# Joining the last own blocks on VectorE and gathering delta's first solved blocks earlier, in an eight-core encoder step

## The chip, the cores and the metric

The kernel runs on all eight cores of one Trainium2 chip. Each core runs the same program on its own inputs and shares nothing with the others but the memory. The time is the device time of the slowest core, in microseconds (us). A row of a trace is of core 1, the slowest one, unless its group says otherwise, and its times count from that core's first instruction.

## What is computed

One step of a one-layer streaming encoder: a first SwiGLU feed-forward stage, a mixing stage with two branches in parallel (sparse attention, and a gated delta rule with a short convolution in front of it), a gated merge of the branches, and a second feed-forward stage. Cut to what matters here:

```python
p = h @ w_in                      # one wide projection: q, k, v, convolution channels, z, merge gates
xc = concat([qb, kb, vb])         # 1536 channels; w_in's own-token columns: q (4 heads), z, gate_a, gate_b
yc = silu(sum(xpad[:, j:j + t] * conv_w[j] for j in range(4)))
q, k = l2norm(q) * DK ** -0.5, l2norm(k)
# per chunk of the delta rule, unit lower triangular system:
lower = where(strict, (k_beta @ k.T) * decay, 0)
sol = triangular_solve(eye + lower, [v * beta, k_beta * exp(gc)])
x = x + (sig(ga) * yA + sig(gb) * yB) @ w_out
```

## The kernel before, in words

A core owns 128 prompt tokens and 16 sample tokens (144 columns, `NOWN`), and for keys and values it computes all 1040 tokens. Every weight matrix is split on the chip into a high and a low part: ScalarE casts the raw block to the high part, VectorE or GpSimd subtracts it to get the low one, and TensorE multiplies with both. A weight block is 128 x 1024 numbers (512 KB).

**Mixing** (`select_and_project`). TensorE goes through 28 weight blocks in the order of `ORDER`: for i = 0 to 7 one key/value block "kv i" (all tokens, about 11.6 us) and two own blocks 2i and 2i + 1 (own tokens, about 2 us each), then the own blocks 16 to 19. Blocks 0 to 3 are the query channels of the convolution, 4 to 7 are z, 8 to 19 are gates. Around TensorE, in each of the eight stages:

- ScalarE casts high parts (`split`, L1127), copies the kv product out of PSUM (`keep_channels`), multiplies the channel with its four taps (`multiply`, L1156 and L1157), copies own products out of PSUM (`keep_own`, L1164) and applies Silu to the convolved channel (L1168).
- GpSimd makes the low part of the kv block (L1096), adds the four tap products (three adds of 128 x 1040, L1245) and joins the two halves of an own product (`add_own`, L1259). An add starts when ScalarE's product of that tap is there; the next stage's taps wait for these adds.
- VectorE picks the largest scores (L1290, L1295), then makes the low parts of the two own blocks of the next stage (L1096), and in the stages 4, 5 and 6 it also runs the convolution of the queries (`convolve_queries`: tap 0 as TENSOR_SCALAR at L1312, the others as SCALAR_TENSOR_TENSOR at L1315, eight instructions a tap).
- SyncE's queue loads weight block n as soon as the low part of block n - 3 is made.

In the last stage GpSimd puts the joins of the own blocks 14, 15 and 16 between its three adds, and 17 to 19 behind them; ScalarE copies each of these blocks out of PSUM ahead of that. TensorE may start own block j when block j - 3 has been copied, as there are three banks. The queries get their Silu (L1218) and Square (L1220) on ScalarE after block 19 has been copied; TensorE sums the squares (L1396, L1397), ScalarE copies the sums (L1222, L1223), and mixing ends for all engines at a common barrier. The attention stage follows.

**Delta** (`delta`). The first tile's triangle `low` is made by TensorE, ScalarE and VectorE (`gaps`, `exps`, `lower`); ScalarE's queue stores it to memory (L2396), SyncE's queue gathers its diagonal blocks of 16 x 16 back (`to_blocks`, L1874), GpSimd inverts these (`solve`, from L2508 on), and SyncE's queue stores and loads the result (L1880, L1890) that VectorE expands (L2227) for the first product of the main loop (`z_level`, L1984). The same loop runs for nine tiles, and a merge and the second feed-forward stage follow. Beside this front, four own gate blocks that mixing left over are multiplied (`gates_left`): their raw weights are loaded by `early.load` (L163) for the blocks -4 to -1. SyncE's queue takes its issues in this order: masks, the sample's state, a gain vector, the four loads, then the gather of tile 0, which first waits until the store of that tile's triangle has landed. VectorE starts the stage with four small instructions, two at L2305 and two at L2308, that prepare planes for later.

Of the kernel before, what the change touches and what calls it, by code (L numbers as in the profile page):

```python
# [24 lines left out]
ALU = mybir.AluOpType  # L25
# [1006 lines left out]
def select_and_project(nc, const, hT, weights, scores, plane_in, conv_w, state_conv, convT, convq, z, gates, sums, tail, hT_own_d,  # L1032
# [12 lines left out]
    with Scope(nc, "sp_") as s:  # L1045
# [22 lines left out]
            "q_state", "q_conv", "q_silu", "q_squared", "q_summed"))  # L1068
        old_part = padded[:, PAD:]
# [52 lines left out]
        def _(act):  # L1122
# [61 lines left out]
            for i in range(NKV - 1):  # L1184
# [11 lines left out]
                split(3 * i + HI + 2)  # L1196
                silu_and_square(i)
# [5 lines left out]
            keep_own(2 * i)  # L1203
            multiply(i, 1)
            split(n + 2)
            keep_own(2 * i + 1)
            multiply(i, 2)
            multiply(i, 3)
            for j in range(LAST, NOWN_BLOCKS):
                n = at_of["own", j]  # L1210
                keep_own(j)
                if n + HI < len(order):
                    split(n + HI)
                if j == LAST + 1:
                    silu_and_square(NKV - 1)
                if j == NOWN_BLOCKS - 1:
                    act.wait_ge(q_conv, CONV_W * 2 * HB)
                    nc.scalar.activation(convq[:, :, 0:NOWN], convq[:, :, 0:NOWN], ACT.Silu).then_inc(q_silu, 1)  # L1218
                    act.wait_ge(q_silu, 1)
                    nc.scalar.activation(q_square, convq[:, :, 0:NOWN], ACT.Square).then_inc(q_squared, 1)  # L1220
# [5 lines left out]
        def _(pool):  # L1226
# [4 lines left out]
            def convolve(i):  # L1231
# [9 lines left out]
                for j, product in ((1, square), (2, third), (3, square)):  # L1241
# [4 lines left out]
                    if i == NKV - 1:  # L1246
                        add_own(LAST - 3 + j)
# [30 lines left out]
            for j in range(LAST + 1, NOWN_BLOCKS):  # L1278
                add_own(j)

        @block.vector
        def _(dve):
# [20 lines left out]
            def convolve_queries(j):  # L1303
# [3 lines left out]
                steps = 2 * HB * j  # L1307
                for h in range(HB):
                    for a, b, w in ((0, 0, P), (P, Q_RUN, SEQ_S)):
                        dst, src, tap = convq[:, h, a:a + w], q_padded[:, h, b + j:b + j + w], taps[:, h, j:j + 1]  # L1310
                        if j == 0:
                            nc.vector.tensor_scalar(dst, src, tap, None, ALU.mult).then_inc(q_conv, 1)  # L1312
                        else:
                            dve.wait_ge(q_conv, steps - 2 * HB + 1)
                            nc.vector.scalar_tensor_tensor(out=dst, in0=src, scalar=tap, in1=dst, op0=ALU.mult,  # L1315
                                                           op1=ALU.add).then_inc(q_conv, 1)
                        steps += 1
# [6 lines left out]
            taps_beside = {NKV - 4: (0, 1), NKV - 3: (2,), NKV - 2: (3,)}  # L1324
# [8 lines left out]
            for j in range(LAST, LAST + 3):  # L1333
                split(j)
# [3 lines left out]
            for j in range(LAST + 3, NOWN_BLOCKS):  # L1338
                split(j)

# [3 lines left out]
            take(sample, 1)  # L1344
            for row in (own, sample):
# [6 lines left out]
        def _(pe):  # L1352
# [21 lines left out]
            def project_own_block(j):  # L1374
                n = at_of["own", j]
                wait_split(pe, n)
                if j >= 3:
# [403 lines left out]
def delta(nc, const, decays, inv_norm, convT, convq, z, state_in_d, delta_norm, bT, new_state, new_state_s, state_stored,  # L1781
# [6 lines left out]
    with Scope(nc, "dl_") as s:  # L1788
# [76 lines left out]
        def _(sp):  # L1865
# [291 lines left out]
        def _(dve):  # L2157
# [146 lines left out]
            for i, plane in enumerate((UPTO, UPTO_S)):  # L2304
                ins = nc.vector.tensor_scalar(bar[:, i, :], const.rest[:, plane, :], -1.0, -FILL, ALU.add, ALU.mult)  # L2305
            ins.then_inc(barred, 1)
            for i, plane in enumerate((DOWN_S, UPTO_S)):
                nc.vector.tensor_copy(triangles[:, i], const.rest[:, plane, :]).then_inc(triangles_kept, 1)  # L2308
            dve.wait_ge(barred, 1)
# [7 lines left out]
            for m in range(AHEAD):  # L2317
# [4 lines left out]
                lower(m)  # L2322
            for j in range(LEFT):
# [731 lines left out]
```

## Time and profile before

| what | value |
|---|---|
| three runs before | 1462.64, 1463.05, 1587.62 us; median 1463.05 |
| the profiled execution | 1461.32 us |
| its span on the slowest core (core 1) | 1459.5 us, first to last instruction |
| TensorE busy on core 1 | 1359.9 us, 93% of the span |
| VectorE, ScalarE, GpSimd busy | 916.1, 488.7, 259.5 us |

The profiled execution's time is 1.8 us longer than its longest span; these 1.8 us lie around the first and the last instruction. Mixing runs from about 889 to 1052 us, attention to 1100, delta to 1278, and merge and second feed-forward to the end.

### The profile page before, as it was taken

The page shows a single profiled execution, that of the slowest core. Times are in us where ns is not written, and L with a number is a line of the kernel's source. Part 1 is how long each engine was busy: PE and PEld are TensorE (multiplying, and loading weights), DVE is VectorE, ACT ScalarE, POOL GpSimd, SP SyncE. Part 2 cuts the span into 40 slices and gives each one's busy share as a digit, 9 for nine tenths or more (in the row PEclk, how much of TensorE's full clock was granted, in tenths as well). Part 3 has the DMA queues.
Part 4 walks back from the last instruction along what each step waited for, and adds up shares of the span by engine and source line. Part 5 has one row for each costly group of instructions (what it writes and reads, how often), then busy time and mean ns, then how long its engine had stood idle before and what let it go on. Part 6 is the DMA issues. An engine that isn't in the chain of part 4 may idle for free. (4 is left out here: it accounts for less than half of the span.)

```text
span 1459.5 us, 22262 instructions; the slowest of 8 cores (1452.8 to 1459.5 us)
## 1 busy us (share of the span) xinstructions
PE 1359.9 (93%) x8519; PEld 1264.6 (87%) x8519; DVE 916.1 (63%) x1612; ACT 488.7 (33%) x870; POOL 259.5 (18%) x436
## 2 busy tenths in 40 slices
PE   5999999999999999999999978998796798889997
PEld 5999999999999999999997867998676788889996
DVE  5455555555555555555545546899544687688876
ACT  5411121111111111111114334776563223356655
POOL 0000000000000000000001001777504676313220
PEclk9999999999999999999999999999898899999999
DMA  6211111111111111111001043222204212257773
GB/s 205 88 44 44 44 44 44 44 44 44 44 44 44 44 44 44 45 54 64 27 1 63 1 153 101 78 87 87 66 2 127 85 27 55 84 186 247 250 250 117
DMA packets 55354, 115.53 MB, mean 79 GB/s; under 512 B 19385, under 2 KB 25529, under 8 KB 54994
## 3 DMA queue, kind: packets, MB, share of 16 engines
q1 hardware_dynamic: 53666, 110.51, 23.3%
q10 hardware_dynamic: 1440, 2.43, 0.4%
q8 instruction: 68, 1.11, 0.3%
q0 software_dynamic: 144, 1.18, 0.3%
q14 instruction: 36, 0.29, 0.1%
HBM read 108.63 MB, written 5.46 MB: 78 GB/s over the span
## 5 line engine op out<-in xcount | busy, mean ns | idle before, releaser
L226 PE MATMUL ffn_p_gate<-ffn_hT,ffn_g_hi 128*128 128x352 f32 (+1 forms) x1056 | 252.8, 323 | 3.0 <-DVE ffn_hT L359 3.0
L226 PE MATMUL ffn_p_up<-ffn_hT,ffn_u_hi 128*128 128x352 f32 (+1 forms) x1056 | 251.4, 321 | 0.0
L587 DVE TENSOR_TENSOR ffn_prod<-ffn_silu,ffn_p_up 128x352 f32<-128x352 f32 (+1 forms) x66 | 34.0, 515 | 297.6 <-ACT ffn_silu L511 297.6
L226 PEld LDWEIGHTS ffn_p_gate<-ffn_hT,ffn_g_hi 128*128 128x128 f32 x1056 | 184.1, 189 | 6.7 <-DVE ffn_hT L359 3.7
L226 PEld LDWEIGHTS ffn_p_up<-ffn_hT,ffn_u_hi 128*128 128x128 f32 x1056 | 182.5, 188 | 0.1
L579 DVE SCALAR_TENSOR_TENSOR o_x<-ffn_p_down,o_x 128x512 f32<-128x512 f32 x280 | 179.6, 684 | 0.7
L226 PE MATMUL ffn_p_gate<-ffn_hT,ffn_g_lo 128*128 128x352 f32 (+1 forms) x528 | 169.8, 322 | 0.0
L226 PE MATMUL ffn_p_up<-ffn_hT,ffn_u_lo 128*128 128x352 f32 (+1 forms) x528 | 169.2, 320 | 0.0
L511 ACT ACTIVATE ffn_silu<-ffn_p_gate 128x352 f32<-128x352 f32 (+1 forms) x66 | 30.4, 461 | 388.7 <-PE ffn_p_up L226 388.7
L763 POOL MEMSET mx_small<- 128x12 f32 x1 | 0.1, 108 | 776.7 <-POOLq L124 776.7
L226 PE MATMUL ffn_p_down<-o_d_hi,o_a_hi 128*128 128x512 f32 x320 | 126.6, 396 | 0.0
L226 PE MATMUL ffn_p_down<-o_d_lo,o_a_hi 128*128 128x512 f32 x320 | 126.6, 396 | 0.0
L226 PE MATMUL ffn_p_down<-o_d_hi,o_a_lo 128*128 128x512 f32 x320 | 126.3, 395 | 0.0
L226 PEld LDWEIGHTS ffn_p_gate<-ffn_hT,ffn_g_lo 128*128 128x128 f32 x528 | 99.7, 189 | 0.0
L226 PEld LDWEIGHTS ffn_p_up<-ffn_hT,ffn_u_lo 128*128 128x128 f32 x528 | 99.3, 188 | 0.0
L226 PE MATMUL sp_p_kv<-h_hT,sp_w_hi 128*128 128x352 f32 (+1 forms) x384 | 93.5, 327 | 5.7 <-DVE sp_w_lo L1096 4.7
L249 PE MATMUL mf_p<-mf_h_hl,ea_w_hi 128*128 128x288 f32 x352 | 91.6, 341 | 1.1 <-DVE mf_h_hl L2748 1.1
L193 DVE TENSOR_TENSOR ea_w_lo<-ea_raw,ea_w_hi 128x1024 fp32r<-128x1024 f32 x60 | 79.6, 1329 | 15.9 <-ACT ea_w_hi L2657 10.2
L504 ACT CAST o_d_hi<-ffn_raw_d 128x1024 fp32r<-128x1024 f32 x22 | 23.1, 1051 | 173.9 <-PE ffn_p_down L689 173.9
L249 PE MATMUL mf_p<-mf_h_hl,ea_w_lo 128*128 128x144 f32 x352 | 76.6, 238 | 0.0
L226 PEld LDWEIGHTS sp_p_kv<-h_hT,sp_w_hi 128*128 128x128 f32 x384 | 67.4, 192 | 6.5 <-DVE sp_w_lo L1096 5.2
L226 PEld LDWEIGHTS ffn_p_down<-o_d_hi,o_a_lo 128*128 128x128 f32 x320 | 60.1, 188 | 14.5
(425 smaller groups left out, 2904.5 us busy)
## 6 DMA issues: line engine op xcount, KB each, us to landing
ea_raw<-in_w_last SPq DMA_DIRECT2D x60, 512.0 KB, 5.0
qk_w_mix<-in_w_mix SPq DMA_DIRECT2D x34, 512.0 KB, 4.0
ffn_raw_g<-in_ffn_gate SPq DMA_DIRECT2D x22, 512.0 KB, 6.0
ffn_raw_u<-in_ffn_up SPq DMA_DIRECT2D x22, 512.0 KB, 6.8
ffn_raw_d<-in_ffn_down SPq DMA_DIRECT2D x22, 512.0 KB, 5.0
mf_raw_d<-in_ffn_down SPq DMA_DIRECT2D x44, 256.0 KB, 5.5
o_x<-in_x SPq DMA_DIRECT2D x7, 512.0 KB, 12.2
lower_d<-dl_low ACTq DMA_DIRECT2D x9, 256.0 KB, 2.1
```

The lines of the kernel that those rows point to most:

```text
L193: pool_or_vector.tensor_tensor(self.w_lo[:, b % self.slots], early.raw[:, b % early.slots], self.w_hi[:, b % self.slots].bitcast(F32), ALU ...
L226: mm = nc.tensor.matmul(out, stationary(k)[a], moving(k)[b], start=(start and at == 0 and i == 0), stop=(stop and 3 * at + i == n - 1))
L249: mm = nc.tensor.matmul(bank[:, 0:n], part, moving[:, 0:n], start=(start and i == 0), stop=(stop and i == 1))
L504: nc.scalar.copy(d_hi[:, n % 2], raw_d[:]).then_inc(dn_hi, 1)
L511: nc.scalar.activation(silu[:, u % 2, 0:width(g)], p_gate[u % 2][:, 0:width(g)], ACT.Silu).then_inc(silu_done, 1)
L579: nc.vector.scalar_tensor_tensor(out=xs, in0=bank[0:rows(t), :], scalar=0.5, in1=xs, op0=ALU.mult, op1=ALU.add).then_inc(added, 1)
L587: nc.vector.tensor_tensor(prod[:, u % 2, 0:width(g)], silu[:, u % 2, 0:width(g)], p_up[u % 2][:, 0:width(g)], ALU.mult).then_inc(prod_done, 1)
L763: nc.gpsimd.memset(small[:, NTP, :], 0.0).then_inc(cleared, 1)
```

## The change

In mixing:

- The own blocks 14 to 19 are no longer copied by ScalarE and joined by GpSimd. VectorE joins them straight out of PSUM, one TENSOR_REDUCE each (`join_own`), and TensorE waits for that instead of the copy when it takes a bank again.
- Tap 0 of the query convolution moves from VectorE to ScalarE: eight instructions at the end of stage 3.
- VectorE's one free turn on the sample's scores (MAX8 and MATCH_REPLACE8 of 16 x 280) moves ahead of the low part of block 16; the low parts of 16 to 19 alternate with the joins of 14 to 17.
- ScalarE applies Silu to the queries ahead of the last tap of stage 7, and Square right behind the last channel's Silu.

In delta:

- SyncE's queue issues loads -4 and -3, the gather of tile 0, loads -2 and -1, and then masks, state and gain.
- VectorE's four small instructions run behind the first `lower`.

```diff
@@ ScalarE, mixing
+                if i == NKV - 5:
+                    act.wait_ge(own_added, HB)
+                    act.wait_ge(q_state, 1)
+                    for h in range(HB):
+                        for a, b, w in ((0, 0, P), (P, Q_RUN, SEQ_S)):
+                            nc.scalar.activation(convq[:, h, a:a + w], q_padded[:, h, b:b + w], ACT.Copy,
+                                                 scale=taps[:, h, 0:1]).then_inc(q_first, 1)
                 silu_and_square(i)
...
             split(n + 1)
-            keep_own(2 * i)
             multiply(i, 1)
             split(n + 2)
-            keep_own(2 * i + 1)
             multiply(i, 2)
+            act.wait_ge(q_conv, ADDS * 2 * HB)
+            nc.scalar.activation(convq[:, :, 0:NOWN], convq[:, :, 0:NOWN], ACT.Silu).then_inc(q_silu, 1)
             multiply(i, 3)
-            for j in range(LAST, NOWN_BLOCKS):
...
+            silu_and_square(i)
+            act.wait_ge(q_silu, 1)
+            nc.scalar.activation(q_square, convq[:, :, 0:NOWN], ACT.Square).then_inc(q_squared, 1)
@@ GpSimd, mixing
-                    if i == NKV - 1:
-                        add_own(LAST - 3 + j)
...
-            for j in range(LAST + 1, NOWN_BLOCKS):
-                add_own(j)
@@ VectorE, mixing
-            taps_beside = {NKV - 4: (0, 1), NKV - 3: (2,), NKV - 2: (3,)}
+            taps_beside = {NKV - 4: (1,), NKV - 3: (2,), NKV - 2: (3,)}
...
-            for j in range(LAST, LAST + 3):
-                split(j)
+            def join_own(j):
+                dve.wait_ge(own_done, j + 1)
+                nc.vector.tensor_reduce(gates[:, j - 2 * HB], p_own[j % 3][:, :, 0:NOWN].rearrange("p a t -> p t a"), AX.X,
+                                        ALU.add).then_inc(own_joined, 1)
             for turn in range(TOPK_S // 8 - (NKV - 1)):
                 find(sample, 1)
                 take(sample, 1)
-            for j in range(LAST + 3, NOWN_BLOCKS):
-                split(j)
+            for j in range(JOINED, NOWN_BLOCKS - 2):
+                split(j + 2)
+                join_own(j)
             find(sample, 1)
...
             take(sample, 1)
+            for j in range(NOWN_BLOCKS - 2, NOWN_BLOCKS):
+                join_own(j)
@@ TensorE, mixing
-                if j >= 3:
+                if j >= 3 + JOINED:
+                    pe.wait_ge(own_joined, j - 2 - JOINED)
+                elif j >= 3:
                     pe.wait_ge(own_copied, j - 2)
@@ SyncE, delta
+            for b in range(-LEFT, 2 - LEFT):
+                early.load(sp, b)
+            to_blocks(0)
+            for b in range(2 - LEFT, early.slots - LEFT):
+                early.load(sp, b)
             sp.dma_start(masks[:], masks_in).then_inc(masks_kept, 16)
...
-            early.load(sp, -LEFT)
-            for b in range(1 - LEFT, early.slots - LEFT):
-                early.load(sp, b)
-            to_blocks(0)
@@ VectorE, delta: the four instructions at L2305 and L2308 become planes()
                 lower(m)
+                if m == 0:
+                    planes()
```

## Rows read from the trace of the kernel before

**Rows 1.** The view of the cores: span and mean granted clock.

```profile
core 1: 1459.5 us, clock 0.974
core 2: 1458.5 us, clock 0.972
```

**Rows 2.** Timeline of TensorE, end of mixing: start, us, what, count, [idle before, releaser].

```profile
1009.10 0.61 PE L239 MATMUL sp_p_own<-h_hT,sp_w_hi 128*128 128x288 f32 x1 [4.17 <-DVE sp_w_lo L1096]
...
1039.64 0.37 PE L239 MATMUL sp_p_own<-h_hT,sp_w_hi 128*128 128x288 f32 x1 [0.99 <-ACT sp_parts L1164]
...
1048.64 0.58 PE L1396 MATMUL sp_p_sum<-const,sp_products 128*128 128x1 f32 x2 [6.81 <-ACT sp_products L1220]
```

**Rows 3.** Busy time by stretch: us, then PE, PEld, DVE, ACT, POOL, PEclk, DMA.

```profile
1008.99:1015.82 6.83, 6.72 (x29) 6.73 (x30) 6.61 (x16) 3.46 (x5) 1.34 (x3) 0.50 0.71 231
```

**Rows 4.** Timeline of TensorE, start of delta and of its main loop.

```profile
1100.15 0.63 PE L1931 MATMUL dl_front<-ident,lt_convT 128*128 128x128 f32 x4 [1.62 <-PEq L124]
1101.23 2.08 PE L1935 MATMUL dl_front<-const,dl_g_cols 128*128 128x128 f32 x8 [0.45 <-POOL dl_g_cols L2486]
...
1136.58 2.05 PE L1984 MATMUL dl_p_z<-dl_Y,dl_low 128*128 128x128 f32 x8 [7.07 <-DVE dl_Y L2227]
```

**Rows 5.** Timeline of GpSimd, start of delta.

```profile
1118.77 0.12 POOL L2508 MEMSET dl_solved<- 32x16 f32 x1 [8.13 <-DMA dl_solved<-lower_d]
```

**Rows 6.** Timeline of SyncE's queue, start of delta.

```profile
1115.56 4.52 SPq L1874 DMA_DIRECT2D dl_solved<-lower_d  x8
```

**Rows 7.** The tile of the stored triangles, 1090 to 1150: landing times of four stores.

```profile
DMA to landing us min/median/max: 2.1/2.7/8.3
```

**Rows 8.** Timeline of VectorE, stages 4 to 7 of mixing.

```profile
989.96 4.16 DVE L1312 TENSOR_SCALAR lt_convq<-sp_q_padded,sp_taps 128x128 f32<-128x128 f32 x8
994.03 1.71 DVE L1315 SCALAR_TENSOR_TENSOR lt_convq<-sp_q_padded,sp_taps,lt_convq 128x128 f32<-128x128 f32 x8
...
1006.90 0.42 DVE L1295 MATCH_REPLACE8 qk_scores<-sp_best,qk_scores 16x280 f32<-16x280 f32 x1
...
1036.05 2.61 DVE L1096 TENSOR_TENSOR sp_w_lo<-qk_w_mix,sp_w_hi 128x1024 fp32r<-128x1024 f32 x1 [0.33 <-ACT sp_w_hi L1127]
```

**Rows 9.** Timeline of ScalarE, stage 3 and the end of mixing.

```profile
971.65 1.07 ACT L1168 ACTIVATE lt_convT<-lt_convT 128x1040 f32<-128x1040 f32 x1 [3.36 <-POOL lt_convT L1245]
...
1044.70 1.07 ACT L1168 ACTIVATE lt_convT<-lt_convT 128x1040 f32<-128x1040 f32 x1 [1.94 <-POOL lt_convT L1245]
...
1047.91 0.68 ACT L1220 ACTIVATE sp_products<-lt_convq 128x576 f32<-128x576 f32 x1
...
1051.42 0.15 ACT L1223 COPY mx_sums<-sp_p_sum 16x4 f32<-16x4 f32 x1
```

**Rows 10.** Timeline of GpSimd, stages 4 to 7 of mixing.

```profile
990.81 2.41 POOL L1096 TENSOR_TENSOR sp_w_lo<-qk_w_mix,sp_w_hi 128x1024 fp32r<-128x1024 f32 x1
...
1005.54 2.37 POOL L1096 TENSOR_TENSOR sp_w_lo<-qk_w_mix,sp_w_hi 128x1024 fp32r<-128x1024 f32 x1
...
1023.65 2.92 POOL L1259 TENSOR_TENSOR tk_gates<-sp_parts 128x144 f32<-128x144 f32 x2
...
1035.16 2.42 POOL L1245 TENSOR_TENSOR lt_convT<-lt_convT,sp_products 128x1040 f32<-128x1040 f32 x1 [3.57 <-ACT sp_products L1157]
...
1042.23 2.43 POOL L1245 TENSOR_TENSOR lt_convT<-lt_convT,sp_products 128x1040 f32<-128x1040 f32 x1
```

**Rows 11.** Instructions of L1315 from 1026 us on: ns min/median/max, first and last start.

```profile
L1315 DVE SCALAR_TENSOR_TENSOR lt_convq<-sp_q_padded,sp_taps,lt_convq x8: 218/279/584, 1026.1 to 1027.9; 128x128 f32<-128x128 f32 x4, 128x16 f32<-128x16 f32 x4
```

**Rows 12.** Groups of instructions, a like join: count | busy us, mean ns | idle.

```profile
L2756 DVE TENSOR_REDUCE mf_p<-mf_p 128x144 f32<-128x288 f32 x8 | 3.7, 460 | 2.8 <-PE mf_p L249 2.8
```

**Rows 13.** Timeline of VectorE, start of delta.

```profile
1103.37 0.69 DVE L2172 TENSOR_TENSOR dl_kdec<-dl_front,mx_c_last 128x512 f32<-128x512 f32 x1
```

**Rows 14.** Core 2: TensorE's first and GpSimd's first solve instruction in delta.

```profile
1101.55 0.66 PE L1931 MATMUL dl_front<-ident,lt_convT 128*128 128x128 f32 x2 [1.62 <-PEq L124]
...
1118.10 0.12 POOL L2508 MEMSET dl_solved<- 32x16 f32 x1 [6.74 <-DMA dl_solved<-lower_d]
```

More of the change, by code:

```diff
@@ L1068, in select_and_project @@
             "q_state", "q_conv", "q_silu", "q_squared", "q_summed"))
+        own_joined, q_first = s.sem("own_joined"), s.sem("q_first")
+        JOINED = LAST - 2
         old_part = padded[:, PAD:]
@@ L1202, in _ @@
             split(n + 1)
-            keep_own(2 * i)
             multiply(i, 1)
             split(n + 2)
-            keep_own(2 * i + 1)
             multiply(i, 2)
+            act.wait_ge(q_conv, ADDS * 2 * HB)
+            nc.scalar.activation(convq[:, :, 0:NOWN], convq[:, :, 0:NOWN], ACT.Silu).then_inc(q_silu, 1)
             multiply(i, 3)
-            for j in range(LAST, NOWN_BLOCKS):
[L1210 to L1220, printed above, removed]
+            silu_and_square(i)
+            act.wait_ge(q_silu, 1)
+            nc.scalar.activation(q_square, convq[:, :, 0:NOWN], ACT.Square).then_inc(q_squared, 1)
             act.wait_ge(q_summed, 1)
@@ L1306, in convolve_queries @@
                 dve.wait_ge(q_state, 1)
-                steps = 2 * HB * j
+                steps = 2 * HB * (j - 1)
                 for h in range(HB):
@@ L1310, in convolve_queries @@
                         dst, src, tap = convq[:, h, a:a + w], q_padded[:, h, b + j:b + j + w], taps[:, h, j:j + 1]
-                        if j == 0:
-                            nc.vector.tensor_scalar(dst, src, tap, None, ALU.mult).then_inc(q_conv, 1)
+                        if j == 1:
+                            dve.wait_ge(q_first, steps + 1)
                         else:
                             dve.wait_ge(q_conv, steps - 2 * HB + 1)
-                            nc.vector.scalar_tensor_tensor(out=dst, in0=src, scalar=tap, in1=dst, op0=ALU.mult,
-                                                           op1=ALU.add).then_inc(q_conv, 1)
+                        nc.vector.scalar_tensor_tensor(out=dst, in0=src, scalar=tap, in1=dst, op0=ALU.mult,
+                                                       op1=ALU.add).then_inc(q_conv, 1)
                         steps += 1
@@ L2302, in step, with planes @@
                     next_state(n - 1)
[L2304 to L2309, printed above, removed]
+            def planes():
+                for i, plane in enumerate((UPTO, UPTO_S)):
+                    ins = nc.vector.tensor_scalar(bar[:, i, :], const.rest[:, plane, :], -1.0, -FILL, ALU.add, ALU.mult)
+                ins.then_inc(barred, 1)
+                for i, plane in enumerate((DOWN_S, UPTO_S)):
+                    nc.vector.tensor_copy(triangles[:, i], const.rest[:, plane, :]).then_inc(triangles_kept, 1)
+                dve.wait_ge(barred, 1)
             def join(out, bank):
```

## The prediction

> **What bounds the kernel now.** I read first the view of the cores, then TensorE's timeline for its idle stretches, and then, for each one, the timeline of the engine that ended it. The cores' spans lie within 1% of each other, core 2 only 1.0 us behind core 1, so a gain has to be there on every core [rows 1]. TensorE carries the span: it works nearly without a break, and what the change can give must come out of its few idle stretches. Near the end of mixing there are three worth the name [rows 2]. Before own block 12 it waits 4.17 us for a low part from VectorE, and right after that its granted clock is 0.50 for 6.83 us, the 1.2 GHz level [rows 3]. Before block 19 it waits 0.99 us for ScalarE's copy. After block 19 it waits 6.81 us for ScalarE's Square. At the start of delta the main loop's first product waits 7.07 us for VectorE's expand [rows 4], and behind that stands a chain: GpSimd sat idle 8.13 us until the gathered blocks landed [rows 5], the gathers were issued at 1115.56 [rows 6], and one of the four stores needed 8.3 us to land where the median is 2.7 [rows 7]. These two ends, of mixing and of delta's front, are what the change touches; attention, the loop and the later stages only move along.
>
> **Mixing, the convolution's tap 0.** VectorE loses eight instructions that took 4.16 us [rows 8]. ScalarE gets eight small ones. A copy of a few columns there takes 0.15, the Square of all four heads 0.68 [rows 9], so the eight lie between 1.2 us (each at 0.15) and 3.3 (the four large ones at 0.68, though each has a quarter of its columns); I allow 2. They run where ScalarE sits idle 3.36 us ahead of its Silu [rows 9], so they cost nothing while they stay below that.
>
> Does VectorE's gain reach TensorE? The 4.16 us were mostly waiting. GpSimd's low part ran from 990.81 to 993.22 [rows 10], and VectorE's next tap ended its eight instructions in 1.71 us when GpSimd had nothing large to do [rows 8]. What happens if tap 1 now meets that same GpSimd instruction? One row bears on it: of the eight instructions of L1315 that began at 1026.14, the longest took 0.58 us against a median of 0.28 [rows 11]. It ended at 1026.72, and GpSimd's joins ended at 1026.57 [rows 10]: it waited for them. So I take it that tap 1 will wait for 993.22 as tap 0 did, and end at about 994.4 instead of 995.74, 1.3 us earlier. If it does not wait, it ends at 991.7, 4.0 us earlier.
>
> The Trainium skill (SBUF — State Buffer, section "SBUF: two separate sides") says that VectorE and GpSimd share one pair of ports under an exclusive lock, which also a VectorE instruction with two SBUF inputs needs against a GpSimd instruction that reads SBUF. By this rule the gain is 1.3 us; by the other reading, that 0.3 us in one instruction is chance, it is 4.0. The trace's one row agrees with the rule.
>
> With 1.3 us, VectorE's selection of stage 5 ends at 1006.0 instead of 1007.32 [rows 8]. GpSimd's low part of the kv block starts at 1005.54 and holds until 1007.91 [rows 10]. VectorE's low part of block 12 started at 1007.8 before, and now waits for that same 1007.91. TensorE's 4.17 us stay, and the low clock behind them. I count zero here; the other reading is a rival below.
>
> **Mixing, the last stage.** From here on ScalarE, GpSimd and VectorE hand the work round. GpSimd's first add stays at 1035.16 and ends at 1037.58 [rows 10]. VectorE's low part of block 19 is behind it as before, until 1038.66 [rows 8]. The second add then runs 2.43 us, to 1041.1, without own joins in between, and the third to 1043.5, or to 1044.1 if VectorE's score masks get in ahead (their price I bound by 0 and the 1.1 us that the low part of block 19 held up GpSimd). Before, the third add ended at 1042.23 + 2.43 = 1044.66. That is 0.6 to 1.2 us, I take 0.9. Behind the third add there were 1051.57 - 1044.66 = 6.9 us: Silu, four joins by way of ScalarE and GpSimd, the queries' Silu, Square, sums, copies. Now the channel's Silu (1.07) is followed by Square, sums and copies, 1051.57 - 1047.91 = 3.7 us as before [rows 9], in all 4.8. The queries' Silu lies ahead of the last tap and costs ScalarE's time, while the second add runs. That is 2.1 us. Sum: 3.0 us earlier, with 2.0 and 4.0 as bounds.
>
> The six joins cost VectorE 0.46 us each by the nearest like row [rows 12], 2.8 us, and the free turn moved ahead of block 16 some 1.1. Both fall where VectorE waits for ScalarE's high parts. If a join took 1.5 us (half of the 2.92 that two joins took on GpSimd [rows 10]) the masks would end some 6 us later and VectorE would close mixing instead of ScalarE; then this part gives nothing. TensorE is not late: own block 19 ends near 1040.4, five microseconds before Square. Two waits are new in queues. ScalarE's wait for the queries' convolution stands ahead of its last tap multiply; VectorE is done with that convolution by 1028, ScalarE is there near 1037. TensorE's wait for a join stands ahead of blocks 17 to 19; joins 14 to 16 are done one to two microseconds before.
>
> **Delta.** VectorE's four small instructions no longer stand ahead of the fade at 1103.37 [rows 13]. The decays' product on TensorE ends only at 1103.31 [rows 4], so the gap that follows the fade can start at 1103.35 instead of 1103.98: 0.6 us (bounds 0 and 1). The store goes out 0.6 earlier, at about 1106.65. How long it needs is the open price: two loads and the own activations (1152 KB) are in flight instead of four loads, masks and state. The bounds are 2.1 and 8.3 us [rows 7]; I take 3.6, nearer to the median 2.7, because some of that traffic stays. So it lands at 1110.3, and the gathers are issued then instead of at 1115.56: 5.3 us. From issue to solve there were 3.2 us [rows 5, 6], and from solve to the loop's first product 1136.58 - 1118.77 = 17.8; both stay. So core 1 gains 5.3 us, with bounds of 0.6 and 6.8.
>
> Loads -2 and -1 and the masks are now behind the store. The two loads are issued by about 1113. With the longest landing here, 8.3 us, they are there at 1121.6, and for two splits, a product and a join of the last block I allow 5 us (an estimate): 1126.6, ahead of the loop's new start at 1131.3. Masks are first needed there too. So they cost nothing, with 4.7 us to spare.
>
> On core 2 the solve began 1118.10 - 1101.55 = 16.6 us after the stage's first instruction [rows 14], against 18.6 on core 1 [rows 4, 5]. Its store was held up less. If both come to 13.3, core 2 gains only 3.2.
>
> **Sum.** Core 1: 1459.5 - 3.0 - 5.3 = 1451.2. Core 2: 1458.5 - 3.0 - 3.2 = 1452.3, now the slowest. With the 1.8 us around the span: 1454.1, so **1454 us**. It is worked out against the profiled execution (1461.3), which lies 1.7 us below the median of the three runs; by the median it would be near 1456.
>
> **Rivals.**
>
> A. Tap 1 doesn't wait for GpSimd, or gets in ahead. VectorE then makes the low part of block 12 about two microseconds earlier, TensorE's 4.17 us shrink to about 1, and the low clock behind them goes. The last stage then starts earlier, until GpSimd's adds or VectorE's selection of stage 6 hold again; from VectorE's 4.0 us less the lost overlap I give it 3 us on top: 1451. For it: only one row of 0.58 us speaks of a wait. Against it: that row ended just behind GpSimd's.
>
> B. The store isn't helped: the own activations alone keep it at 8.3 us. Delta then gives only the 0.6 us: 1461.3 - 3.0 - 0.6 = 1457.7. For it: those 1152 KB are still ahead. Against it: the other stores landed in 2.1 to 2.7.
>
> C. Mixing gives nothing, as VectorE's joins and masks become its end: core 2 then sets the time with 1458.5 - 3.2 + 1.8 = 1457. Against it: 0.46 us a join.
>
> D. Slower: the later weights become the bound of delta's front. Place: loads -2 and -1, behind a store that must land first. Every microsecond that they land after 1126.3 (1131.3 - 5) delays the loop, one for one. To lose also mixing's 3.0 us they would have to land after 1126.3 + 5.3 + 3.0 = 1134.6, 21.6 us after issue; at 24 us the time is about 1464. Against it: no store here needed over 8.3.
>
> **How the numbers follow.** Chances: forecast 0.50, A 0.18, B 0.15, C 0.13, D 0.04. The range must hold A to C with their bounds: 1454.1 less 1.5 (store at 2.1) and less 3 (A) less 1 is 1448; B with mixing's lower bound 2.0, and the 1.7 us between this execution and the median, is about 1460.4. So 1448 to 1460.5; the forecast's own range is 1451 to 1457.5. A change of 2% is 29 us, about what a measurement of this kernel can tell from none. No case comes near that: within 2% 0.98, faster 0.01, slower 0.01.
>
> **What would show it.** Right: own block 12 still waits about 4 us with 1.2 GHz behind it; the sums of squares start near 1045.6 and mixing ends near 1048.5; no copies of own blocks 14 to 19 on ScalarE; the gather is issued some 10 us after delta's first instruction instead of 15.4, and the loop's first product comes about 31 us after it instead of 36.4. Wrong: no stall before block 12 (A); a store of 8 us (B); VectorE the last to reach the barrier (C); a loop that waits for gate products (D).

## The result and the profile after

The changed kernel takes 1453.74 us (median of 4 runs, 1453.62 to 1456.01) against 1462.85 us (median of 4, 1462.11 to 1587.62); the ratio, worked out without the run of 1587.62, is 0.9944, with a 95% interval of 0.9931 to 0.9956. The forecast was 1454 us. On the chips of the experiments some cores showed a mean clock of 0.95 to 0.96 in part of the executions of most kernels, the kernel before among them, so the time of an experiment, and of the kernel before beside it, is given here as the median of the executions in which each of the eight cores had 0.968 or more, and its stages are read from such cores alone; with most of the others counted in, the ratios to the kernel before lie between 0.9886 and 1.0000 and decide nothing at the size of these differences.

The view of the cores (span, mean granted clock):

```profile
core 1: 1451.8 us, clock 0.975
core 2: 1450.2 us, clock 0.975
...
core 5: 1451.5 us, clock 0.973
```

Core 1 lost 7.7 us and core 2 lost 8.3 [rows 1]. TensorE's timeline on core 1, first in mixing, then at the start of delta, at its main loop and inside the loop:

```profile
1010.09 0.61 PE L239 MATMUL sp_p_own<-h_hT,sp_w_hi 128*128 128x288 f32 x1 [4.03 <-DVE sp_w_lo L1098]
...
1038.35 0.40 PE L239 MATMUL sp_p_own<-h_hT,sp_w_hi 128*128 128x288 f32 x1 [0.67 <-DVE sp_w_lo L1098]
...
1044.81 0.58 PE L1399 MATMUL sp_p_sum<-const,sp_products 128*128 128x1 f32 x2 [4.24 <-ACT sp_products L1220]
...
1096.02 0.63 PE L1935 MATMUL dl_front<-ident,lt_convT 128*128 128x128 f32 x4 [1.33 <-PEq L124]
...
1126.74 1.62 PE L1988 MATMUL dl_p_z<-dl_Y,dl_low 128*128 128x128 f32 x6 [7.42 <-DVE dl_Y L2231]
...
1195.63 0.63 PE L1962 MATMUL dl_front<-ident,dl_qhat 128*128 128x128 f32 x4 [1.76 <-ACT dl_vb L2388]
```

Against [rows 2, 4]: the wait before block 12 is still there (4.03 against 4.17 us), the sums of squares start at 1044.81 instead of 1048.64, and the loop's first product comes 30.72 us after delta's first one instead of 36.43. The wait in front of that product is not shorter (7.42 against 7.07): what got shorter is the whole chain, and TensorE idles through its end as before. The last line is new, and it is taken up below.

VectorE's timeline: stage 4, the end of mixing, and one instruction of the loop.

```profile
988.53 6.60 DVE L1311 SCALAR_TENSOR_TENSOR lt_convq<-sp_q_padded,sp_taps,lt_convq 128x128 f32<-128x128 f32 x8
...
1006.84 4.33 DVE L1098 TENSOR_TENSOR sp_w_lo<-qk_w_mix,sp_w_hi 128x1024 fp32r<-128x1024 f32 x2
...
1034.63 0.45 DVE L1331 TENSOR_REDUCE tk_gates<-sp_p_own 128x144 f32<-128x288 f32 x1
...
1043.92 1.23 DVE L1350 TENSOR_TENSOR qk_scores<-qk_scores,sp_padded 128x1024 f32<-128x1024 f32 x1
...
1190.79 2.10 DVE L2168 TENSOR_TENSOR dl_E_up<-dl_gap,dl_bar 128x512 f32<-128x512 f32 x1
```

GpSimd's timeline for the same stretches, with its first solve:

```profile
987.67 3.21 POOL L1245 TENSOR_TENSOR lt_convT<-lt_convT,sp_products 128x1040 f32<-128x1040 f32 x1
...
991.81 2.47 POOL L1098 TENSOR_TENSOR sp_w_lo<-qk_w_mix,sp_w_hi 128x1024 fp32r<-128x1024 f32 x1
...
1006.62 2.33 POOL L1098 TENSOR_TENSOR sp_w_lo<-qk_w_mix,sp_w_hi 128x1024 fp32r<-128x1024 f32 x1
...
1034.79 8.29 POOL L1245 TENSOR_TENSOR lt_convT<-lt_convT,sp_products 128x1040 f32<-128x1040 f32 x3 [2.30 <-ACT sp_products L1159]
...
1108.88 0.12 POOL L2516 MEMSET dl_solved<- 32x16 f32 x1 [3.68 <-DMA dl_solved<-lower_d]
...
1191.30 1.03 POOL L2494 TENSOR_TENSOR dl_g_cols<-mx_g,const 128x512 f32<-128x512 f32 x1
```

VectorE lost tap 0's 4.16 us and got 0.6 us for it: tap 1, which took 1.71 us before and ended at 995.74 [rows 8], now takes 6.60 and ends at 995.13, 0.85 behind GpSimd's low part (991.81 + 2.47 = 994.28). One instruction of it shows how:

```profile
988.53 2.51 DVE L1311 SCALAR_TENSOR_TENSOR lt_convq<-sp_q_padded,sp_taps,lt_convq 128x128 f32<-128x128 f32 x1
```

It ends at 991.04, behind GpSimd's add (987.67 + 3.21 = 990.88), and the like instructions without a neighbour take 0.34. The low part of block 12 then starts beside GpSimd's low part of the key/value block (1006.62 to 1008.95) and TensorE waits for it as before.

ScalarE's timeline: the eight new instructions, and the end of mixing.

```profile
967.78 2.08 ACT L1204 ACTIVATE lt_convq<-sp_q_padded,sp_taps 128x128 f32<-128x128 f32 x8
...
1028.99 1.05 ACT L1129 CAST sp_w_hi<-qk_w_mix 128x1024 fp32r<-128x1024 f32 x1 [4.52 <-DMA qk_w_mix<-in_w_mix]
...
1036.80 0.67 ACT L1216 ACTIVATE lt_convq<-lt_convq 128x576 f32<-128x576 f32 x1
...
1043.11 1.07 ACT L1170 ACTIVATE lt_convT<-lt_convT 128x1040 f32<-128x1040 f32 x1 [4.41 <-POOL lt_convT L1245]
1044.09 0.67 ACT L1220 ACTIVATE sp_products<-lt_convq 128x576 f32<-128x576 f32 x1
...
1047.59 0.15 ACT L1223 COPY mx_sums<-sp_p_sum 16x4 f32<-16x4 f32 x1
```

From the end of the third add (1043.08) to the last copy it is now 4.66 us; before it was 6.9 [rows 9, 10]. VectorE's last instruction of mixing ends at 1045.15, 2.6 us before ScalarE's, so ScalarE still closes the stage.

SyncE's queue, and the landing times of the stored triangles (their view as in [rows 7]):

```profile
1105.24 1.77 SPq L1877 DMA_DIRECT2D dl_solved<-lower_d  x4
```

```profile
L2404 ACTq DMA_DIRECT2D lower_d<-dl_low x4: 326/328/336, 1102.5 to 1139.1; - x4
...
DMA to landing us min/median/max: 2.7/3.7/5.0
```

The first store goes out at 1102.5, and the gather that waits for it at 1105.24: 2.7 us, against 8.3 before [rows 6, 7].

The clock by stretches, for the 6.83 us behind the wait of block 12 (as in [rows 3]) and for a stretch of the loop (columns: us, then PE, PEld, DVE, ACT, POOL, PEclk, DMA share, GB/s):

```profile
1009.98:1016.81 6.83, 6.72 (x35) 6.72 (x36) 6.61 (x16) 4.77 (x7) 2.39 (x4) 0.64 0.71 224
1222.90:1226.70 3.80, 3.66 (x18) 3.66 (x19) 1.26 (x4) 1.58 (x2) 2.86 (x13) 0.55 0.01 4
```

Behind the wait of block 12 the clock is low again, 0.64 in the mean against 0.50, and the wait itself is still there. The second stretch is taken up with the loop, below.

### All cores, by stage

One core of one execution isn't enough here: the stage's start alone lies between 885.0 and 889.6 us on the eight cores of the changed kernel. The table therefore gives means over the cores of each profiled execution (all eight; cores 0 to 5 in e2, e3, e4 and e12), each worked out from marks in that core's trace. "Mixing" runs from its first product to the end of its last sum of squares, "solve" from delta's first product to GpSimd's first solve, "front" from delta's first product to the first of the main loop, "loop" from there to the first product of the merge. The number of executions behind a time stands in brackets.

| kernel | time | mixing | solve | front | loop |
|---|---|---|---|---|---|
| before | 1462.85 (4) | 162.09 | 17.60 | 35.32 | 141.31 |
| changed | 1453.74 (4) | 158.20 | 13.18 | 30.96 | 141.97 |
| e1 mixing part alone | 1458.57 (4) | 158.17 | 17.68 | 35.23 | 142.07 |
| e2 delta part alone | 1457.09 (2) | 161.97 | 13.80 | 31.55 | 141.86 |
| e3 tap 0 on VectorE | 1454.18 (5) | 158.16 | 14.02 | 31.86 | 141.69 |
| e4 tap 1 late | 1454.63 (5) | 158.67 | 13.24 | 30.95 | 142.27 |
| e5 other turns, tap 1 late | 1454.24 (10) | 158.55 | 14.13 | 31.64 | 142.41 |
| e6 other turns | 1453.90 (9) | 158.51 | 13.97 | 31.39 | 141.85 |
| e7 all loads first | 1456.69 (1) | 158.66 | 16.56 | 33.35 | 141.93 |
| e8 small transfers first | 1457.65 (1) | 158.39 | 16.13 | 34.02 | 142.21 |
| e9 channels first | 1451.12 (5) | 156.05 | 13.41 | 30.93 | 142.08 |
| e10 e5 and e9 | 1452.12 (9) | 156.53 | 13.79 | 31.26 | 141.90 |
| e11 changed, again | 1454.19 (4) | 158.30 | 13.25 | 30.98 | 142.32 |
| e12 e9, again | 1452.07 (6) | 156.57 | 13.34 | 30.77 | 142.17 |

The kernel before, on the same chips: 1461.80 beside e1 to e4, 1461.62 beside e5 to e8, 1461.00 beside e9 and e10, 1461.95 beside e11 and e12 (9 to 16 executions each). Counted from its first product, mixing ends 3.9 us earlier, delta's front is 4.4 shorter, attention 0.3; the loop is 0.7 longer.

### The profile page after: what moved, and what is told of

It reads as the page before. It is cut to its first block and busy times, and to the rows that moved or that the text cites. A ratio compares the mean times of both kernels' runs of the same rounds, so it can differ in the third digit from the quotient of the medians.

```text
span 1451.8 us, 22250 instructions; the slowest of 8 cores (1443.1 to 1451.8 us)
## 1 busy us (share of the span) xinstructions
PE 1356.8 (93%) x8519; PEld 1261.4 (87%) x8519; DVE 919.0 (63%) x1610; ACT 488.1 (34%) x872; POOL 256.4 (18%) x430
## 3 DMA queue, kind: packets, MB, share of 16 engines
q10 hardware_dynamic: 1440, 2.43, 0.4%
## 6 DMA issues: line engine op xcount, KB each, us to landing
o_x<-in_x SPq DMA_DIRECT2D x7, 512.0 KB, 13.3
```

## The experiments

**e1 and e2: each part alone.**

e1 is the changed kernel without these lines and with the old order in their place; e2 is the kernel before with them, and without the hunks of mixing.

```diff
+            for b in range(-LEFT, 2 - LEFT):
+                early.load(sp, b)
+            to_blocks(0)
+            for b in range(2 - LEFT, early.slots - LEFT):
+                early.load(sp, b)
...
+                if m == 0:
+                    planes()
```

> The kernel before with the mixing part of the change alone (joins, tap 0 on ScalarE, the order of Silu and Square); delta's front as before. Theory (the two parts don't touch each other): mixing ends 3.5 to 4 us earlier on every core, measured from the stage's first product (before: sums of squares start 159.75 us after it on core 1, with the change 155.88), delta's front stays at 36.4 us on core 1 and 34 to 36 on the others, and the time is 3.5 to 4 us shorter than before, near 1459. Rival 1 (what mixing gives is taken back at delta's front, where the same transfers end at the same time): under 1.5 us. Rival 2 (the mixing part also carries some of delta's gain, as its barrier comes at another moment for the queues): over 5.5 us.

> The kernel before with the delta part alone (order of SyncE's issues, four small instructions of VectorE behind the first triangle); mixing as before. Theory: the first store lands in about 2.7 us instead of up to 8.3, the gather goes out 9 to 10 us after the stage's first product, the loop's first product comes 30.7 to 32.5 us after it on every core (before 34.3 to 36.4), and the time is 3 to 5.5 us shorter than before, near 1458.5. If the loop's later 2 us on cores 1 and 5 of the changed kernel (144.4 and 143.6 against 142.2 and 140.4) belong to the delta part, they show here too and the gain is nearer to 3; if they come from where the two parts together put the loop, the loop takes 140.4 to 142.2 here. Rival: the parts overlap, and this one alone gives over 7 us or under 1.5.

e1 came to 1458.57 us (1457.28 to 1459.06), 3.2 below its own kernel before (1459.28 to 1464.06), with mixing 3.9 shorter and the front as before. e2 came to 1457.09, from two executions only, 4.7 below; its front is 3.8 shorter and mixing unchanged. Together 7.9 us, and e3, which behaves as the changed kernel, gained 7.6 on the same chip. Within this noise the parts add up: mixing is as long in e1 as with both parts (158.17 and 158.20), and delta's front in e2 within 0.6 us (31.55 and 30.96). The loop is no shorter with one part than with both (142.07 in e1, 141.86 in e2, 141.97 changed), so neither part can be named as what makes it longer.

**e3: tap 0 back on VectorE.**

```diff
-            taps_beside = {NKV - 4: (1,), NKV - 3: (2,), NKV - 2: (3,)}
+            taps_beside = {NKV - 4: (0, 1), NKV - 3: (2,), NKV - 2: (3,)}
```

> The changed kernel with tap 0 of the query convolution back on VectorE. Theory (the 4.16 us of tap 0 were waiting for GpSimd's low part, which tap 1 now waits for in its place): no difference from the changed kernel over 1 us: taps 0 and 1 end within 1 us behind the end of GpSimd's low part plus 1.7, own block 12 waits 4 us in both, time 1453 to 1455. Rival (tap 0 really cost VectorE its 4.16 us): the selection of stage 5 ends 3 to 4 us later, own block 12 waits 7 to 8 us instead of 4, time 1457 to 1459.

1454.18 us, mixing 158.16 against 158.20. VectorE's timeline of e3, taps 0 and 1:

```profile
989.62 4.16 DVE L1301 TENSOR_SCALAR lt_convq<-sp_q_padded,sp_taps 128x128 f32<-128x128 f32 x8
993.69 1.72 DVE L1304 SCALAR_TENSOR_TENSOR lt_convq<-sp_q_padded,sp_taps,lt_convq 128x128 f32<-128x128 f32 x8
```

From 989.62 to 995.41 both taps take 5.8 us, against 6.60 for tap 1 alone in the changed kernel. The theory holds: over half of the 4.16 us was a wait (the third of tap 0's eight instructions took 2.51 us, the last five 0.22 to 0.27 each), and without tap 0 it passed on to the next instruction.

**e4: tap 1 away from GpSimd's low part.**

```diff
-            taps_beside = {NKV - 4: (1,), NKV - 3: (2,), NKV - 2: (3,)}
+            taps_beside = {NKV - 3: (1, 2), NKV - 2: (3,)}
```

> The changed kernel with tap 1 moved on VectorE from the end of stage 4 to the end of stage 5, ahead of tap 2; nothing is left out. Theory (VectorE's small instructions with two SBUF inputs can't start while GpSimd's low part runs, so tap 1 costs 6.6 us where it stands, and that is what makes the low part of block 12 late): the selection of stage 5 ends some 6.5 us earlier, own block 12 waits under 1 us, and no stretch at 1.2 GHz follows; tap 1 then waits in stage 5 for GpSimd's low part, the selection of stage 6 ends at about the same time as now, and part of the gain comes back as a wait of up to 2.5 us before own block 14. Net 2 to 4 us faster than the changed kernel, 1450 to 1452. Rival 1 (block 12 waits for ScalarE's high part or its load, not for VectorE): no difference, 1454. Rival 2 (the selection of stage 6 now sets the whole): own block 14 waits 4 us instead of block 12, time 1454 or slower.

TensorE's timeline of e4, core 1; the rows are the starts of the last key/value block and of the own blocks 14 and 19:

```profile
1007.25 0.59 PE L226 MATMUL sp_p_kv<-h_hT,sp_w_hi 128*128 128x352 f32 x2 [0.94 <-POOL sp_w_lo L1098]
1022.94 0.40 PE L239 MATMUL sp_p_own<-h_hT,sp_w_hi 128*128 128x288 f32 x1 [3.98 <-DVE sp_w_lo L1098]
1035.61 0.40 PE L239 MATMUL sp_p_own<-h_hT,sp_w_hi 128*128 128x288 f32 x1 [1.03 <-DVE sp_w_lo L1098]
```

The wait before block 12 is gone on every core and a wait of 4.0 us stands before block 14 instead: rival 2, to the number. Block 12 starts 4.5 us earlier (115.98 against 120.49 us after the stage's first product, means), and mixing ends 0.5 later. VectorE's row in e4 says what taps 1 and 2 together cost now:

```profile
1003.89 6.05 DVE L1311 SCALAR_TENSOR_TENSOR lt_convq<-sp_q_padded,sp_taps,lt_convq 128x128 f32<-128x128 f32 x16
```

The time, 1454.63 us, is no better than the changed kernel's; 1450 to 1452 was expected.

**e5 and e6: less of VectorE's work in front of blocks 12 and 14.** VectorE idles 3.05 and 2.50 us in stage 0 of the changed kernel; two selection turns of 2.66 us each go there. The turns by stage are 7, 5, 5, 5, 4, 4, 2 in e5, which also has tap 1 where e4 put it, and 7, 5, 5, 5, 4, 3, 3 in e6, with tap 1 where the change put it; before they were 5, 5, 5, 5, 4, 4, 4.

```diff
-                select(PER + (i < PER))
+                select(TURNS[i])
```

> The kernel with tap 1 late (as in the run before), and with VectorE's selection turns spread otherwise over the seven stages: 7, 5, 5, 5, 4, 4, 2 instead of 5, 5, 5, 5, 4, 4, 4; the sum of 32 stays and nothing is left out. Theory (VectorE is busy without a break from stage 2 on, and only its sum of work decides where TensorE waits; it idles 3.05 and 2.5 us in stage 0, which two turns of 2.66 us can fill): own block 12 waits under 1 us and own block 14 too; no stretch at 1.2 GHz of over 1 us follows in mixing's stages 4 to 7; sums of squares start 149.5 to 151.5 us after the stage's first product instead of 155.5, and the time is 4 to 6 us below the changed kernel's 1453.7: 1447.5 to 1450. Rival 1 (with VectorE out of the way GpSimd's adds or ScalarE set the same end): sums of squares stay above 154 us, time 1452 to 1454. Rival 2 (two more turns in stage 0 delay block 2 or 3 and TensorE waits there): a wait of 1 to 3 us near 30 us after the stage's start and a gain of 2 to 3 us less.

> The changed kernel with the turns 7, 5, 5, 5, 4, 3, 3 and tap 1 where the change put it. Theory (only VectorE's sum of work counts): the low part of block 12 starts some 3 us earlier; own block 12 waits under 1.5 us instead of 4.0, own block 14 under 1.5; sums start 150 to 152.5 us after the stage's first product; 1448 to 1451. Rival (the port must be taken out of the way as well, as the low parts of blocks 12 and 13 now meet GpSimd's last add): own block 12 still waits 2 us or more, sums above 153, 1452 to 1454.

TensorE's timeline of e5, core 1; the rows are the starts of the own blocks 6, 14 and 16 and of the sums of squares:

```profile
954.73 0.40 PE L239 MATMUL sp_p_own<-h_hT,sp_w_hi 128*128 128x288 f32 x1 [0.93 <-DVE sp_w_lo L1098]
...
1025.23 0.40 PE L239 MATMUL sp_p_own<-h_hT,sp_w_hi 128*128 128x288 f32 x1 [0.88 <-DVE sp_w_lo L1098]
1030.84 0.40 PE L239 MATMUL sp_p_own<-h_hT,sp_w_hi 128*128 128x288 f32 x1 [1.42 <-DVE sp_w_lo L1098]
...
1044.31 0.59 PE L1399 MATMUL sp_p_sum<-const,sp_products 128*128 128x1 f32 x2 [3.79 <-ACT sp_products L1220]
```

Before blocks 12 and 14 TensorE now waits under 1 us on every core, as short as the theory wanted (new are 0.9 us before block 6 and 1.4 before block 16), and mixing ends no earlier: 158.55 and 158.51 against 158.20. The times are 7.4 and 7.7 us below their kernel before, and the changed kernel, in e11, is 7.8 below its own. So e5's rival 1 was right; in e6 the waits came out as its theory had them and the time as its rival had it. Something else sets the end, and one number is the same in every kernel: VectorE's low part of block 14 ends 136.3 to 136.6 us after the stage's first product, as a mean (before 136.27, changed 136.25, e4 136.56, e5 136.39, e6 136.64). The raw weights of block 17 are loaded behind it, and ScalarE starts their high part at 139.7 to 140.2 in all five. In e5 VectorE begins that low part 2 us earlier (132.9), but then it runs beside GpSimd's adds, 3.46 us instead of 1.23 on core 1. ScalarE's timeline of e5:

```profile
1028.49 1.05 ACT L1129 CAST sp_w_hi<-qk_w_mix 128x1024 fp32r<-128x1024 f32 x1 [3.29 <-DMA qk_w_mix<-in_w_mix]
1029.44 0.80 ACT L1139 COPY sp_padded<-sp_p_kv 128x352 f32<-128x352 f32 x2
```

The last key/value product was done at 1024.35 (block 14's start, 1025.23, less its wait of 0.88), and its copy stands behind this high part in ScalarE's queue until 1029.44, 5.1 us later. The chain that ends mixing starts at that copy.

**e9 and e10: the copy first.**

```diff
-            split(n)
             keep_channels(i)
             multiply(i, 0)
-            split(n + 1)
+            split(n)
             multiply(i, 1)
-            split(n + 2)
+            split(n + 1)
             multiply(i, 2)
+            split(n + 2)
```

> The changed kernel with ScalarE's last stage of mixing in another order: it copies the last key/value product and multiplies it with tap 0 before it makes the high part of own block 17, and the high parts of 18 and 19 each move one step back as well. Theory (what ends mixing now is the chain from the last key/value product over ScalarE's taps and GpSimd's three adds, and in front of it ScalarE waits 4.5 us for the weights of block 17, 1.3 us of them after that product has ended): GpSimd's first add starts 1.5 to 2 us earlier measured from the start of own block 14, own blocks 18 and 19 together wait up to 2 us more, which lies beside the adds; sums of squares start 153.5 to 154.2 us after the stage's first product instead of 155.5; time 1452 to 1453. Rival 1 (the high parts are the tighter chain: TensorE's last own block, then VectorE's joins end it): sums at 155.5 or later, no difference. Rival 2 (GpSimd's adds start earlier but last longer beside VectorE's low parts of 17 to 19): sums at 154.5 to 155.5, within 1 us of the changed kernel.

> The selection turns 7, 5, 5, 5, 4, 4, 2 with tap 1 late, and ScalarE's last stage in the new order. Theory (in the run with those turns the last key/value product ended some 2 us earlier, and ScalarE gave that back by waiting 3.3 us for the weights of block 17 in front of it): both gains show together; sums of squares start 151.5 to 153 us after the stage's first product, time 1450 to 1451.5. Rival (the two share one bound further on, GpSimd's adds beside VectorE's low parts, or TensorE's lower clock behind the stalls of blocks 14 and 16): sums at 153.5 to 155.5, no better than the order alone.

e9 came to 1451.12 us (1450.75 to 1452.19), 9.9 below its kernel before, and mixing to 156.05. Three views of e9, core 1, of ScalarE, GpSimd and TensorE:

```profile
1029.05 0.17 ACT L1137 COPY sp_padded<-sp_p_kv 128x16 f32<-128x16 f32 x1 [2.16 <-PE sp_p_kv L226]
```

```profile
1033.20 9.15 POOL L1245 TENSOR_TENSOR lt_convT<-lt_convT,sp_products 128x1040 f32<-128x1040 f32 x3 [3.28 <-ACT sp_products L1159]
```

```profile
1044.09 0.38 PE L1399 MATMUL sp_p_sum<-const,sp_products 128*128 128x1 f32 x2 [1.73 <-ACT sp_products L1220]
```

ScalarE now waits for the product itself. As a mean GpSimd's first add starts 4.5 us after block 14 instead of 7.3, and its three adds last 9.6 us instead of 8.3, where they meet VectorE's low parts of 17 to 19; 2.1 us are left at the stage's end. e10, with the turns of e5 as well, is no better (1452.12, 8.9 below its kernel before; mixing 156.53): its rival was right. Its trace shows why; ScalarE's timeline of e10, core 1, tap 0 and the high part of block 17:

```profile
1024.08 1.15 ACT L1158 ACTIVATE lt_convT<-sp_padded,sp_taps 128x1024 f32<-128x1024 f32 x1 [0.98 <-POOL sp_padded L1235]
...
1025.59 1.05 ACT L1129 CAST sp_w_hi<-qk_w_mix 128x1024 fp32r<-128x1024 f32 x1 [0.17 <-DMA qk_w_mix<-in_w_mix]
```

The last key/value product is done 2.7 us earlier than in e9 (135.49 against 138.16 us after the stage's first product, means), and yet the high part of block 17 starts at 140.06 against 140.12. On every core ScalarE first waits 1.0 us, ahead of tap 0, for a small copy of GpSimd's, and then up to 0.6 us for block 17's weights, whose load goes out, as before, when VectorE's low part of block 14 ends (136.36 against 136.42). Tap 1's product stands behind that high part, and GpSimd's first add, which waits for it, starts at 142.44 against 142.49.

**e11 and e12: the changed kernel and e9 on one chip.**

> The changed kernel itself, beside the next run on the same chip. 1453 to 1455 where no core's clock is low; sums of squares 155.5 us after the stage's first product.

> The new order of ScalarE's last stage alone, once more, beside the changed kernel on the same chip. Theory (the order takes 1.9 us off mixing's end on every core and touches nothing else): 1.5 to 2.5 us below the changed kernel, 1451 to 1452.5. Rival (the earlier time below 1452 was the chip's): under 0.7 us of difference.

1454.19 us (1452.98 to 1454.81) and 1452.07 us (1451.45 to 1452.23): the two sets of times don't overlap, and mixing ends at 158.30 and 156.57. e9 is the shortest version here, some 2 us below the changed kernel, as its theory said.

**e7 and e8: what held up the store.**

In e7 all four loads stand ahead of the gather:

```diff
-            for b in range(-LEFT, 2 - LEFT):
+            for b in range(-LEFT, early.slots - LEFT):
                 early.load(sp, b)
             to_blocks(0)
-            for b in range(2 - LEFT, early.slots - LEFT):
-                early.load(sp, b)
```

In e8 the three lines of `masks`, `S_s` and `gain` stand ahead of the first loads, and the rest is as in the changed kernel:

```diff
+            sp.dma_start(masks[:], masks_in).then_inc(masks_kept, 16)
...
             for b in range(-LEFT, 2 - LEFT):
                 early.load(sp, b)
             to_blocks(0)
```

> The changed kernel with all four loads ahead of the gather of tile 0 (masks, state and gain stay behind it). Read from all eight cores: the time from delta's first product to GpSimd's first solve (before 16.6 to 18.7 us, changed kernel 12.0 to 14.9). Theory (the two later loads, 1 MB, are what the first store stood behind): 16 to 18 us. Rival (masks, state and gain with their many small packets, and their place ahead of the loads, held the store up): 12 to 15 us.

> The changed kernel with masks, state and gain ahead of the loads again, then the loads -4 and -3, the gather of tile 0, and the loads -2 and -1. Read from all eight cores as in the run beside it. Theory (the later loads held the store up): 12 to 15 us from delta's first product to the first solve, as in the changed kernel. Rival (masks, state and gain did): 16 to 18 us. If both runs come out between 14 and 17, the store shares the transfer with whatever is in flight and each half of the move gave its part.

The landing times of the stored triangles on core 1, e7 and then e8:

```profile
DMA to landing us min/median/max: 2.4/2.6/7.0
```

```profile
DMA to landing us min/median/max: 2.3/2.8/5.7
```

From the store's issue to the gather's it is, as a mean of eight cores, 7.2 us in the kernel before, 6.0 with all loads first, 6.3 with the small transfers first, 2.95 in the changed kernel. (The other nine kernels with the changed order have 3.2 to 3.9.) Solve comes to 16.56 and 16.13 us, from one execution each: the third outcome that was written down, and even there not in halves. Either group alone in front costs most of the wait; only the removal of both gives the gain. The traces show where the step lies. In the changed kernel the two loads ahead of the gather have landed when the store goes out, on seven of eight cores (core 1: 1100.28 and 1101.82 against 1102.51), and the store's first packet starts 0.8 to 2.2 us after its issue. With all loads first, SyncE's loads land until 4 to 7 us after that issue, with the small transfers first until 5 to 8, and the first packet starts after 2.9 to 4.0 and 2.2 to 3.9 us, nearly as late as in the kernel before (3.5 to 3.9). The large step lies between a SyncE queue that still has work when the store comes and one that has none. The Trainium skill (DMA: Bandwidth & Descriptors, section "Queues, rings and completion order") says that each DMA engine takes turns between the queues that have work for it. That agrees with a store in ScalarE's queue that is late when SyncE's queue is full; that turns are taken packet by packet, as the page has it, no run here shows.

## Why the prediction was right, point by point

**Mixing: right in its mechanism, 0.9 us too small.** Forecast 3.0 us, measured 3.87 on core 1 (155.88 against 159.75 to the sums) and 3.9 as a mean, inside its bounds of 2 and 4. By its terms, as means counted from the start of block 14:

- "GpSimd's first add stays" was wrong: it starts 0.58 us earlier (7.33 against 7.91). ScalarE's copy of block 14, one of those the change removes, stood right in front of that tap in the kernel before (0.38 us on core 1), and the prediction counted only GpSimd's side of the removal.
- The three adds take 8.30 instead of 9.51 us: 1.2, where 0.9 was taken and 0.6 to 1.2 allowed.
- From the last Silu to Square it is 0.98 instead of 3.21 us: 2.2, where 2.1 was forecast.

A join costs 0.45 us (0.46 was taken), ScalarE's eight instructions 2.08 (2 was taken), and VectorE is done 2.6 us before the end, so rival C is out.

**The wait before block 12: right that it stays, and for the reason given.** Tap 1 waits for GpSimd's low part until 994.28 and ends at 995.13 (forecast 994.4, on a run whose GpSimd was 1 us later); e3 shows the same from the other side. The Trainium skill (SBUF — State Buffer, section "SBUF: two separate sides") has the rule: an exclusive lock on the port pair that the two engines share, which a VectorE instruction with two SBUF inputs needs too while GpSimd reads SBUF. This trace agrees, with 2.51 us for an instruction that otherwise takes 0.34. What the prediction had wrong stands in rival A: it gave 3 us for the removal of that wait. e4, e5 and e6 removed it or cut it to 0.9 us and gained nothing, as the chain from block 14's low part over block 17's weights to ScalarE ran beside it all the time; in e10, where ScalarE takes the key/value product first, two further waits of ScalarE hold the first add to the same moment.

**Delta: right, with two terms off in opposite directions.** On core 1 the front is 5.71 us shorter; the forecast was 5.3. The store goes out 0.62 earlier (0.6 forecast). It lands in 2.73 us instead of 8.29; 3.6 was taken, so this term was 0.9 too small, and rival B is out. The prediction had two loads still in flight beside the store; on core 1 they had landed before it went out. From the gather's issue to the solve it is 3.64 instead of 3.21 us ("both stay" was forecast); as a mean 3.75 against 3.28, with the two later loads and the small transfers now right behind the gathers. From solve to the loop's first product it is 17.86, unchanged. The later loads cost the loop nothing: its first product still waits for VectorE's expand, so rival D is out.

**What was not in the prediction: the loop.** It was taken as unchanged, and on core 1 it takes 144.41 us instead of 142.22. This 2.2 us hid the 0.9 us too little in mixing, the 0.4 in delta and 0.3 in attention: 8.3 was forecast for core 1, 7.7 measured. Two things are in its rows: an instruction of VectorE that takes 2.10 us beside GpSimd's (1190.79 to 1192.88, GpSimd until 1192.33), where before it took 0.69, and behind which TensorE waits 1.76 for ScalarE, and a stretch of 3.8 us at a granted clock of 0.55, partly the 1.2 GHz level, where the kernel before ran at 1.00 in its like stretch. As a mean over cores the loop lies between 141.31 and 142.41 us in all kernels. The kernel before, of which one execution was profiled, has the shortest of the fourteen, so whether the 0.66 between before and changed is the change's is not shown either way. Why a core meets this and another doesn't stays open.

**The total: right partly by balance.** Core 2 was forecast as the slowest, at 1452.3; it took 1450.2, and core 1 was slowest with 1451.8. Of core 2's 8.3 us, 1.9 lie ahead of mixing, where nothing was changed (its first product there comes at 888.55 instead of 890.48), and its front gave 1.8 instead of the forecast 3.2, as its solve came 14.91 us after delta's first product where 13.3 was assumed. 1454.1 against 1453.74 us is closer than the terms were: by the medians the gain is 9.1 us, and for these the prediction itself gave a time near 1456.

## What to carry to other kernels

A wait of the busiest engine is worth only what the chain beside it leaves: before block 12 TensorE waited 4 us in plain sight, and three kernels that removed the wait or most of it gained nothing, while a reordering of three casts on ScalarE, busy a third of the span, gained 2 us. To find such a place, follow what ends the stage back across engine queues, and look at what stands ahead in a queue, not only at what it waits for. When work moves off an engine, count the queue places that it leaves on every engine that took part in it.

## What the runs showed of the hardware

VectorE's small instructions with two SBUF inputs and GpSimd's took turns: of the eight of tap 1, the first four each ended 0.03 to 0.16 us behind one instruction of GpSimd, the first behind an add and the fourth behind the whole low part, which is how 1.71 us became 6.60. Tap 0's instructions on VectorE, which read one tile and a scalar for each partition, waited alike: one of them took 2.51 us. It goes both ways: GpSimd's add of 2.43 us took 3.21 where VectorE made a low part. VectorE's joins out of PSUM took 0.45 us wherever they stood. A store of 256 KB needed 2.7 us or 8.3 by whether another queue still had work when it was issued, and the dependence was not a sum: with either of two groups of transfers in front it was 6.0 to 6.3 us from issue to gather, with both 7.2, with neither 2.95.
